# A mixture-of-experts loop: a ring of nine half chunks for rounded weights with a lead of four chunks, and another release for a GpSimd step

**Profiler page.** The page is one execution under the profiler, slowest core; times in us unless marked ns, Lnnn a source line. Parts: engine busy times, 40 slices in busy tenths (PEclk is TensorE's granted clock), DMA queues, the critical chain, the costliest instruction groups (busy, mean ns, idle before and its releaser), DMA issues.

```text
span 3034.6 us, 35824 instructions
## 1 busy us (share of the span) xinstructions
PE 2843.0 (94%) x12878; PEld 2225.2 (73%) x12878; DVE 1834.3 (60%) x1942; ACT 1423.0 (47%) x1857; POOL 344.2 (11%) x317
## 2 busy tenths in 40 slices
PE   7999999995999999999997689999999989899999
PEld 1547888874777777777776568888877767788887
DVE  3435664454798989989898764544332784354432
ACT  2323323323777777777875543333223457433321
POOL 1200100042100101001016300000012221000000
PEclk9999999996999999999999799999999999899999
DMA  6920732323799998999998452222221110022221
GB/s 237 334 83 28 272 144 84 127 70 146 298 380 360 362 370 350 381 358 362 373 353 343 37 93 84 98 97 97 97 92 70 57 55 29 29 97 97 97 97 70
DMA packets 92833, 546.93 MB, mean 180 GB/s; under 512 B 9472, under 2 KB 21136, under 8 KB 34416
## 3 DMA queue, kind: packets, MB, share of 16 engines
q1 hardware_dynamic: 82016, 486.70, 43.3%
q0 software_dynamic: 10416, 58.53, 5.5%
q10 hardware_dynamic: 288, 0.15, 0.0%
HBM read 516.51 MB, written 41.42 MB: 184 GB/s over the span
## 4 chain that ended last, share of the span: by engine, by line
PE 76%; DVE 11%; issue 6%; ACT 4%; DMA 1%; DVEq 0%; POOL 0%; SPq 0%; ACTq 0%; POOLq 0%; PEldq 0%
PE bank L408 41%; PE bank L346 6%; PE bank L1359 6%; PE bank L1363 5%; PE bank L1362 5%; DVE expert_low L2454 3%; ACT expert_high L1833 1%; PE bank L1343 1%; PE bank L1624 1%; DVE arena L2583 1%; DVE expert_x_low L2539 1%; PE bank L1551 1%; PE bank L1632 1%; DVE parts_a L835 1%; PE bank L1613 1%
## 5 line engine op out<-in xcount | busy, mean ns | idle before, releaser
L2454 DVE TENSOR_TENSOR expert_low<-arena,expert_high 128x2048 fp32r<-128x2048 f32 x291 | 690.7, 2404 | 87.9 <-ACT expert_high L1833 70.3
L1833 ACT ACTIVATE expert_high<-arena 128x1024 fp32r<-128x1024 f32 x582 | 599.5, 1059 | 202.5 <-PE bank L1359 126.8
L835 DVE TENSOR_TENSOR weight_parts<-ring_pages,weight_parts 128x1024 fp32r<-128x1024 f32 x185 | 227.2, 1229 | 463.6 <-ACT weight_parts L827 462.5
L827 ACT ACTIVATE weight_parts<-ring_pages 128x1024 fp32r<-128x1024 f32 x185 | 195.9, 1060 | 410.8 <-PE bank L408 398.2
L408 PE MATMUL bank<-high_b,weight_parts 128*128 128x512 f32 x1168 | 373.0, 401 | 8.5 <-DVE weight_parts L835 6.3
L1359 PE MATMUL bank<-expert_high,expert_x_low 128*128 128x512 f32 x768 | 305.6, 398 | 21.9 <-DVE expert_low L2454 20.3
L1363 PE MATMUL bank<-expert_low,expert_x_high 128*128 128x512 f32 x768 | 300.5, 391 | 0.0
L1362 PE MATMUL bank<-expert_high,expert_x_high 128*128 128x512 f32 x768 | 300.1, 391 | 0.0
L408 PEld LDWEIGHTS bank<-high_b,weight_parts 128*128 128x128 f32 x1168 | 220.5, 191 | 68.7 <-issue 20.7
L408 PE MATMUL bank<-low_b,weight_parts 128*128 128x512 f32 x584 | 230.1, 394 | 0.0
L408 PE MATMUL bank<-high_g,weight_parts 128*128 128x512 f32 x608 | 217.2, 392 | 2.2 <-DVE low_g L2706 2.2
(11 more groups left out here) (505 smaller groups left out, 4563.5 us busy)
## 6 DMA issues: line engine op xcount, KB each, us to landing
arena<-in_we_stream SPq DMA_DIRECT2D x294, 1024.0 KB, 6.7
ring_pages<-in_wb_stream SPq DMA_DIRECT2D x93, 1024.0 KB, 4.8
ring_pages<-in_wa_stream SPq DMA_DIRECT2D x49, 1024.0 KB, 4.8
arena<-in_mod POOLq DMA_DIRECT2D x16, 1024.0 KB
xbuf<-arena POOLq DMA_DIRECT2D x25, 512.0 KB, 15.9
arena<-xbuf SPq DMA_DIRECT2D x17, 512.0 KB, 7.3
ybuf<-arena SPq DMA_DIRECT2D x16, 512.0 KB, 2.6
arena<-kd SPq DMA_DIRECT2D x16, 256.0 KB, 13.0
```

The source lines that it names most:

```text
L827: nc.scalar.activation(high, src, ACT.Copy).then_inc(weights_high, 1)
L835: nc.vector.tensor_tensor(low, src, high.bitcast(F32), ALU.subtract).then_inc(weights_split, 1)
L1833: nc.scalar.activation(ehigh[c % HIGH_E][:, at], ring_e[c % RING_E][:, at], ACT.Copy) \
L2454: nc.vector.tensor_tensor(elow[c % RING_E][:], ring_e[c % RING_E], ehigh[c % HIGH_E][:].bitcast(F32), ALU.subtract).then_inc(weights_split ...
```

**Old kernel.**

| | before |
|---|---|
| median of 3 runs | 3039.64 us (3036.76 to 3043.68) |
| profiled execution, span of its instructions | 3034.6 us |
| PE busy | 2843.0 us (94%) |
| DVE busy | 1834.3 us (60%) |
| ACT busy | 1423.0 us (47%) |
| POOL busy | 344.2 us (11%) |
| mean granted TensorE clock | 0.966 |
| DMA moved | 546.93 MB, 180 GB/s over the span |

**Task.**

```python
def moe_ffn(h, w_router, b_router, w_g, w_u, w_d):
    ...                                   # route each token to two experts
    x_blk = h_pad[buf_tok].reshape(n_blocks, MOE_BLOCK, d)   # blocks of 128 rows, one expert each

    def expert_block(args):
        xb, e = args
        return (jax.nn.silu(xb @ w_g[e]) * (xb @ w_u[e])) @ w_d[e]

    y_blk = lax.map(expert_block, (x_blk, block_e)).reshape(-1, d)
    ...                                   # weigh and add the two rows of each token
```

**Modification.** The rounded weights get one tile of nine half chunks in place of three whole chunks, and ScalarE and VectorE work four chunks ahead in place of three. `expert_low` splits its subtraction in two where a chunk's halves lie at the ring's two ends. To make room, the x row shares its page with the y row (so its load waits for the y store of the block before), the product of silu and up is written over silu's page (`hh = hs`), and the row of gates `gate_moe` moves to another page and is loaded after the token rows are stored. GpSimd's power step n is released when the low part of chunk 15 of block n is made, and no longer by the copy of y in the block before.

```diff
@@ -81,7 +81,8 @@
 HALF = 8
 CHUNKS_E = 18
 RING_A, RING_E, RING_M = 4, 6, 2
-HIGH_E = 3
+HIGH_E = 9
+LEAD_E = 4
 
 
 JOBS_A = ["modrow0", "ssx", "ssc"] + [f"modrow{n}" for n in range(1, 4)] + ["mod1", "lrx", "lrc", "kx0", "kc0"]
@@ -485,7 +486,7 @@
                 with nc.sbuf_tensor(name, [P] + list(shape), F32R) as t:
                     return t
 
-        ehigh = [parts_page(f"expert_high_{r}", 2 * r, CH * P) for r in range(HIGH_E)]
+        ehigh = parts_page("expert_high", 0, HIGH_E * KF)
         elow = [parts_page(f"expert_low_{r}", 29 + 2 * r, CH * P) for r in range(RING_E)]
         xhigh, xlow = parts_page("expert_x_high", 9, KT, BLK), parts_page("expert_x_low", 10, KT, BLK)
         hhigh, hlow = parts_page("expert_h_high", 16, FET, BLK), parts_page("expert_h_low", 17.5, FET, BLK)
@@ -649,16 +650,16 @@
 
 
         ring_e = [page(29 + 2 * r, CH * P) for r in range(RING_E)]
-        xrow = page(8, D)
+        xrow = page(19, D)
         hs = page(11, 2, 512)
         yrow = page(19, D)
-        hh = page(41, 2, 512)
+        hh = hs
         silu_once = page(48.375, 1)
         x1t = page(12, NTX, D)
         yg = [page(8, NTX, D), page(29, NTX, D)]
         ug = page(37, S5G, NTX, S5H)
         rows = page(33, 2, D)
-        gate_moe = page(6, D)
+        gate_moe = page(41, D)
         jobs_e = ["g0", "u0", "g1", "u1", "h0", "g2", "u2", "h1", "xa", "xb", "h2", "d0", "d1"]
         JE = {n: i for i, n in enumerate(jobs_e)}
 
@@ -676,6 +677,11 @@
             S[n] = sem(n)
 
         turned_at = {n: i for i, n in enumerate(("h0", "h1", "xa", "xb", "h2"))}
+
+        def high_part(half, n=1):
+
+            at = half % HIGH_E * KF
+            return ehigh[:, at:at + n * KF]
 
         def load_plan(eng):
 
@@ -901,9 +907,9 @@
                 sp.dma_start(ring_e[c % RING_E], io["we_stream"][0, c]).then_inc(weights_in_e[c % RING_E], 16)
             sp.wait_ge(weights_used, CHUNKS_A)
             sp.wait_ge(S["b_s5_in"], 80)
-            sp.dma_start(gate_moe, scratch["gd"].partition_broadcast(P)).then_inc(S["gains_in"], 16)
             n_blocks = load_plan(sp)
             sp.wait_ge(S["rows_stored"], 16 * 2 * NTX)
+            sp.dma_start(gate_moe, scratch["gd"].partition_broadcast(P)).then_inc(S["gains_in"], 16)
             sp.wait_ge(S["onehot"], 1)
             sp.dma_start(xrow, scratch["xbuf"][0:BLK, :]).then_inc(S["x_row_in"], 16)
             with sp.Fori(0, n_blocks) as i:
@@ -911,6 +917,7 @@
                 for c in range(RING_E, CHUNKS_E):
                     if c == 8:
                         sp.wait_ge(S["turned_split"], i * 5 + 2)
+                        sp.wait_ge(S["y_stored"], i * 16 + 16)
                         sp.dma_start(xrow, scratch["xbuf"][bass.ds(i * BLK + BLK, BLK), :]).then_inc(S["x_row_in"], 16)
                     sp.wait_ge(weights_used_e, i * 2 * CHUNKS_E + (2 * c + 3))
                     load_weights(c, e)
@@ -1051,8 +1058,7 @@
 
             pool.wait_ge(S["plan_ready"], 1)
             for n in range(S5G // 4):
-                if n:
-                    pool.wait_ge(S["y_copied"], 2 * n - 1)
+                pool.wait_ge(weights_split_e, CHUNKS_E * n + 16)
                 g = slice(4 * n, 4 * n + 4)
                 tv = tmpc.rearrange("p (g k h) -> p g k h", g=4, h=S5H)
                 c0, c1 = (cc[:, i, g, :].unsqueeze(2).to_broadcast([P, 4, S5T + 1, S5H]) for i in range(2))
@@ -1370,7 +1376,8 @@
                         if kt % 4 == 0:
                             pe.wait_ge(weights_split_e, i * CHUNKS_E + (c + 1))
                         at = slice((kt % 4) * 512, (kt % 4 + 1) * 512)
-                        ins = three(ps[:], xhigh[:, kt, :], xlow[:, kt, :], ehigh[c % HIGH_E][:, at],
+                        within = slice((kt % 2) * 512, (kt % 2 + 1) * 512)
+                        ins = three(ps[:], xhigh[:, kt, :], xlow[:, kt, :], high_part(2 * c + kt % 4 // 2)[:, within],
                                     elow[c % RING_E][:, at], kt == 0, kt == KT - 1, kt % 2 == 0)
                     ins.then_inc(bank_done_e, 1)
 
@@ -1400,7 +1407,8 @@
                         pe.wait_ge(weights_split_e, i * CHUNKS_E + (c + 1))
                     for n in range(2):
                         at = slice((kt % 2) * D + n * 512, (kt % 2) * D + (n + 1) * 512)
-                        ins = three(down[n][:], hhigh[:, kt, :], hlow[:, kt, :], ehigh[c % HIGH_E][:, at],
+                        within = slice(n * 512, (n + 1) * 512)
+                        ins = three(down[n][:], hhigh[:, kt, :], hlow[:, kt, :], high_part(2 * c + kt % 2)[:, within],
                                     elow[c % RING_E][:, at], kt == 0, kt == FET - 1, n == 0)
                         if kt == FET - 1:
                             ins.then_inc(bank_done_e, 1)
@@ -1830,10 +1838,10 @@
                     act.wait_ge(weights_in_e[c % RING_E], landed)
                 act.wait_ge(weights_used_e, used)
                 at = slice(half * D, (half + 1) * D)
-                nc.scalar.activation(ehigh[c % HIGH_E][:, at], ring_e[c % RING_E][:, at], ACT.Copy) \
+                nc.scalar.activation(high_part(2 * c + half), ring_e[c % RING_E][:, at], ACT.Copy) \
                     .then_inc(weights_high_e, 1)
 
-            for c in range(HIGH_E):
+            for c in range(LEAD_E):
                 for half in range(2):
                     expert_high(c, half, 2 * RING_E, 16)
             act.wait_ge(S["logit_max"], 1)
@@ -1858,12 +1866,11 @@
                 def high(*chunks):
                     for c in chunks:
                         for half in range(2):
-                            expert_high(c % CHUNKS_E, half, i * 2 * CHUNKS_E + (2 * c + half + 8),
+                            expert_high(c % CHUNKS_E, half, i * 2 * CHUNKS_E + (2 * c + half + (14 - HIGH_E)),
                                         i * (16 * CHUNKS_E // RING_E) + 16 * (c // RING_E + 1))
 
                 def gate(n):
                     ps = result_e(act, i, f"g{n}")
-                    act.wait_ge(S["h_made"], i * 3 + (n + 2 if n else 3))
                     nc.scalar.activation(hs[:, n % 2, :], ps[:], ACT.Silu).then_inc(S["sig_ready"], 1)
                     act.wait_ge(S["sig_ready"], i * 3 + (n + 1))
                     act.sem_inc(bank_free_e[bank_e[f"g{n}"][0]], 1)
@@ -1873,25 +1880,25 @@
                                          result_e(act, i, f"h{n}")[:], ACT.Copy).then_inc(S["turned_high"], 1)
 
                 nc.scalar.activation(silu_once, eps[:], ACT.Silu)
-                high(3, 4)
+                high(4, 5)
                 gate(0)
-                high(5, 6, 7, 8)
+                high(6, 7, 8, 9)
                 gate(1)
-                high(9, 10)
+                high(10, 11)
                 turned_high(0)
-                high(11, 12)
+                high(12, 13)
                 gate(2)
-                high(13, 14)
+                high(14, 15)
                 turned_high(1)
                 for n in range(2):
                     nc.scalar.activation(xhigh[:, 4 * n:4 * n + 4, :].rearrange("p a b -> p (a b)"),
                                          result_e(act, i, f"x{'ab'[n]}")[:], ACT.Copy) \
                         .then_inc(S["turned_high"], 1)
-                high(15, 16)
+                high(16, 17)
                 turned_high(2)
-                high(17, 18, 19, 20)
+                high(18, 19, 20, 21)
             act.wait_ge(S["y_stored"], n_blocks * 16 + 16)
-            for r in range(HIGH_E, RING_E):
+            for r in range(LEAD_E, RING_E):
                 act.wait_ge(weights_in_e[r], n_blocks * (16 * CHUNKS_E // RING_E) + 16)
             act.sem_inc(S["moe_stored"], 1)
 
@@ -2451,10 +2458,16 @@
 
             def expert_low(c, made):
                 dve.wait_ge(weights_high_e, made)
-                nc.vector.tensor_tensor(elow[c % RING_E][:], ring_e[c % RING_E],
-                                        ehigh[c % HIGH_E][:].bitcast(F32), ALU.subtract).then_inc(weights_split_e, 1)
-
-            for c in range(HIGH_E):
+                low, raw = elow[c % RING_E], ring_e[c % RING_E]
+                if 2 * c % HIGH_E == HIGH_E - 1:
+                    nc.vector.tensor_tensor(low[:, 0:KF], raw[:, 0:KF], high_part(2 * c).bitcast(F32), ALU.subtract)
+                    nc.vector.tensor_tensor(low[:, KF:], raw[:, KF:], high_part(2 * c + 1).bitcast(F32), ALU.subtract) \
+                        .then_inc(weights_split_e, 1)
+                else:
+                    nc.vector.tensor_tensor(low[:], raw, high_part(2 * c, 2).bitcast(F32), ALU.subtract) \
+                        .then_inc(weights_split_e, 1)
+
+            for c in range(LEAD_E):
                 expert_low(c, 2 * c + 2)
             ps = result(dve, "route")
             link(nc.vector.tensor_copy(prob[:], ps[:, 0:NTX * NE].rearrange("p (t e) -> p t e", t=NTX)))
@@ -2532,7 +2545,6 @@
 
             n_blocks = load_plan(dve)
             dve.sem_inc(S["h_made"], 3)
```

(16 more changed lines are left out.)

**After the run.** Change in run time: +0.85%.

| | before | after |
|---|---|---|
| median | 3040.18 us | 3065.25 us (3062.09 to 3069.46) |
| ratio to before, 95% interval | | 1.0085 [1.0072, 1.0099] |
| span of the profiled execution | 3034.6 us | 3064.6 us |
| first and last store of y | 825.3 and 1644.5 us | 830.9 and 1680.9 us |
| period of a block (the fifteen between these stores) | 54.61 us | 56.67 us |

The change made the kernel slower by 25 us. In the profiled spans (30.0 us apart) 5.6 us lie ahead of the first store of y, 30.8 us in the fifteen periods behind it, and 6.4 us are won back after the last store.

A forecast was written before the change was run, and what follows sets the result against it. TensorE was taken as nearly always fed, losing 34.3 us to low-part waits; 2.1 us a block less 1.2 given back, times 16, is 14 us, less about 2 at the start: 3027 us, between 3003 and 3049 us.

The forecast's parts named there:

- The waits for low parts of chunks would go: Expert loop: all 34.3 us of TensorE's waits for expert_low, about 2.1 us in each of sixteen blocks, could go.
- The gain that was promised: Expert loop: 16 x (2.1 - 1.2), 14 us, after the weight stream takes back 1.1 to 1.2 us a block.
- Only the store of y would be touched by the fourth low part, by 0.7 us a block: Block's end: a fourth low part ahead of the copy of y delays the store, and chunk 6's load behind it, about 0.7 us.
- The slower case, 3055 us: Fourth low part waits for its load; store of y and chunk 6 come 2.5 us later; new wait 2.9 us a block.
- Where VectorE reads PSUM the power step would disturb less: GpSimd's step moves from the block's start, where the subtraction beside it takes 3.52 not 2.30 us, to made, h_low, x_low.
- About 2 us at the loop's start: Loop's start: about 2 us lost to the gate row's load and the fourth chunk's preparation.
- one of its two reasons: Loop's start: the gate row loaded in front of the first x row, and the fourth chunk prepared there; together about 2 us.

**Why the prediction was wrong.**

The forecast was 3027 us, faster; the kernel took 3065.25 us against 3040.18 us, outside the range and on the other side.

Some words first. VectorE's subtraction makes the *low part* of a weight chunk, 2.3 us each. `made` is its product of silu and up, called h; the *turns* are TensorE's transposes of h and x, twelve of them at the end of the up products. The *power step* is GpSimd's work in each block, and its *release* is what it waits for: the copy of y before, chunk 15's low part after.

**The main cause.** The fourth chunk of lead was put into VectorE's queue ahead of the copy of y, and with it every low part one place ahead of the small operations (`made` and the low parts of h). From the twelve turns to the store of y VectorE has almost no idle time, and what follows hangs on this stretch: TensorE's down products on `made` and h, SyncE's load of the next block's chunk 6 on the store, 2.1 us behind it. The stretch grew from 25.0 to 27.9 us, the period of a block from 54.61 to 56.67 us. From the store to the next turns it takes 28.8 to 28.9 us here and in three other kernels, whose stretches are 26.3, 27.0 and 27.4 us and whose periods are 55.23, 55.87 and 56.19 us: among these four a longer stretch is a longer period, nearly one for one. With the ring, the pages and the four chunks kept, but the old order, the fourth low part behind the copy of y and the old release, the kernel took 3012.6 us and the stretch 23.3 us. With the changed order and the same old release it took 3064.23 us: the places in the queues alone are worth 51.6 us, and ScalarE's part of that order was worth under 5 us where it was timed by itself. Of the change as it stands, the move of the copy of y ahead of the fourth low part alone gave back 17 us (3047.97 us).

| order of the queues | old release | release by chunk 15 |
|---|---|---|
| before, ring of three chunks | 3040 us | 3057.32 us |
| as in the change | 3064.23 us | 3065.25 us |
| as in the change, fourth low part behind the copy of y | not run | 3047.97 us |
| old order, fourth low part ahead of the copy of y | not run | 3086.33 us |
| old order, fourth low part behind the copy of y | 3012.60 us | 3049.16 us |

The two halves don't add: the new order and ring cost 24 us by themselves, the release 17 us by itself, the two together 25 us, and 53 us come back when both are put right. Each lengthens the same stretch (to 27.4, 27.0 and 27.9 us), and with the changed order the step meets other operations, as told below.

The steps of the prediction:

- *The waits for low parts of chunks would go: right in the main.* From 800 to 1640 us TensorE's fell from 34.3 to 9.3 us, and ScalarE's for TensorE from 118.6 to 12.8 us. The gain that was promised is there, but only where VectorE's order leaves it: 27 us in the kernel of 3012.6 us.
- *Only the store of y would be touched by the fourth low part, by 0.7 us a block: wrong, and the step that failed.* The store came 2.9 us later behind the turns, and the small operations, whose delay the sum left at nothing, came later too: `made` by 1.9 us and the last low part of h by 2.4 us. The lead was taken for work done earlier, at no cost to what stands behind it; but one more chunk's part stands ahead of each small operation. In one block TensorE waited 0.74 us for `made` and 0.33 and 1.91 us for h, and from 800 to 1640 us 10.3 us and 33.3 us in all. VectorE's queue runs in order in the trace: a 0.68 us `made`, whose last input TensorE had ended at 1199.80, starts at 1206.59, when the 4.49 us of two low parts end. The Trainium skill, "TensorE: Matmul & The Clock Gate", section "Architectural detail: the array is 16× 32×32, not 1× 128×128", says that ScalarE's and VectorE's queues are strict FIFO; VectorE's rows agree.
- *The slower case, 3055 us: near in time, for the most part another way.* It had the fourth low part wait for its load, the store come 2.5 us later and TensorE wait for chunk 6. The store did come 2.9 us later, but the wait for the last low part's load is only 0.5 us of that: VectorE waits 0.83 us for its rounding, before 0.32 us. Of the rest 1.9 us lie ahead of `made` and 0.5 us are low parts that the power step lengthens. TensorE then waited for `made` and h, and little for chunks.
- *Where VectorE reads PSUM the power step would disturb less: right for this order, wrong as a property of the release.* Released by chunk 15, it fell beside `made` and the low parts of h and x and took 1.22, 1.23 and 1.44 us; putting the release back moved the time by 1 us. In the old order the same release lets it run beside low parts of chunks: 3.15, 3.15 and 3.36 us, four low parts in 11.29 us and not 8.90, and 36.6 us on the kernel.
- *About 2 us at the loop's start: right in size, for one of its two reasons.* From the last scatter of the rows to the first turn went 7.96 us before and 10.04 us after, with the gate row now in front of the x row. The fourth chunk prepared there cost nothing (61.30 and 61.32 us from the norm to that scatter). The 6.4 us won behind the loop were not foreseen.

The first explanation from the trace was also half a one. It blamed the order in front of h alone and expected 3025 to 3040 us from putting it back; the kernel took 3086.33 us, since a fifth low part then stood between h and the copy of y: with the copy alone moved ahead of it, it took 3049.16 us.

How the 51.6 us share out between the two places in the queue, ahead of the small operations and ahead of the copy of y, stays open: the old release with the changed order and the copy ahead of the fourth low part was not run. With the release by chunk 15 the copy's place is worth 17 us in the changed order and 37 us in the old one, and the old order, once the copy is ahead, is worth nothing (3047.97 and 3049.16 us): it ends TensorE's 30.0 us of waits for h, but the power step then falls beside the low parts. In the first of these two kernels the x row's load also waits for the store of y to land, 13.2 us in all, since the two rows share a page.

**What to carry to other kernels.**

A deeper lead is not free on an engine that runs in order: list what stands behind each extra piece, up to the point that the next round's loads wait for, and put the extra piece behind that point. Here one low part of 2.3 us on the wrong side of the copy and of the small operations turned 27 us of gain into 24 us of loss, both with the old release. When two changes are joined, time each with the other and without: a release that is harmless in one order cost 36.6 us in another.

**What the runs showed of the hardware.**

A GpSimd `tensor_tensor` of 128 x 576 takes 1.22 us beside VectorE operations that read one operand from PSUM and 3.15 to 3.36 us beside subtractions with both operands in SBUF, which lengthen too: 11.29 us for four in place of 8.90. The Trainium skill, "SBUF — State Buffer", section "Who interferes with whom", says that a VectorE instruction with two SBUF inputs contends with a GpSimd instruction that reads SBUF, and one with at most one such input, outside the two-port modes, does not; these rows agree with it.

After a wait of 1.91 us for a low part of h, in the kernel after, TensorE's matmuls started 0.43 us apart for some three microseconds and then 0.23 us apart again, which is the lower and the higher of its clock's levels (1.2 and 2.4 GHz). Its timeline there:

```profile
1216.77 0.63 PE L1365 MATMUL bank<-expert_high,expert_h_low 128*128 128x512 f32 x1
1217.20 0.63 PE L1368 MATMUL bank<-expert_high,expert_h_high 128*128 128x512 f32 x1
...
1222.44 0.39 PE L1365 MATMUL bank<-expert_high,expert_h_low 128*128 128x512 f32 x1
1222.66 0.39 PE L1368 MATMUL bank<-expert_high,expert_h_high 128*128 128x512 f32 x1
```

Seven matmuls at the lower level took 3.0 us where they take 1.6 us, so this wait cost TensorE 1.4 us more than its own length. It did not lengthen the block: seven of the fifteen periods have such a stretch and eight have none, and both kinds last 56.5 to 56.9 us. The granted clock from 820 to 1600 us is 0.99 in the mean, and 1.00 before.
